# Expert 0 of a mixture of experts taken weight quarter by weight quarter, its down weights and expert 1's first quarter asked for during the output projection

## The edit

On SP, quarter 0 of expert 1 is asked for ahead of the output projection's stores. Down half 0 of expert 0 follows when the first half of w_out has been read for the last tile (`wo_free`), down half 1 when the last tile is done; both stand ahead of the last store to `h_rows`. In the expert loop quarter 0 of expert 2 is asked for as soon as expert 0 has left that quarter. Since `ring_more` lies over buffers of the earlier stages, the x row of the tail tile, the turned rows, the zero row and the counts move to others, and the x row of the tail tile is now loaded last, behind the router bias.

On TensorE expert 0 goes by k on the outside: for k = 0 to 5 all three row groups, then k = 6 and 7 group by group. The gates are turned and picked after k = 3 of all groups, and `pick` for expert 1 stands behind the last group. On VectorE expert 0's group 1 comes ahead of `slot_rows`. The gates' results go to other PSUM banks.

```diff
 def xn(t):
-    return part(QK, D * t, D) if t < 4 else part(VN, 0, D)
+    return part(QK, D * t, D) if t < 4 else part(X1, 0, D)
...
-zrow = part(X1, 0, 512)
-hfT = [part(QI, n * 1024, KD, P) for n in range(2)]
+zrow = part(KI, 0, 512)
+hfT = [part(X1, (2 + n) * D, KD, P) for n in range(2)]
...
-rt_before = part(X1, 3 * D, NTILE + 1, NE)
+rt_before = part(KI, 160, NTILE + 1, NE)
...
+PICKED = 3
...
 # SP
-for t in range(NTILE):
+for t in range(4):
     sp.dma_start(xn(t)[0:TROWS[t]], xnat[...]).then_inc(S["xn_in"], 16)
...
 sp.dma_start(rt_br, b_router.partition_broadcast(P)).then_inc(S["late_in"], 16)
+sp.dma_start(xn(4)[0:TROWS[4]], xnat[4 * P:4 * P + TROWS[4]]).then_inc(S["xn_in"], 16)
+gu_load(0, 1, 1)

 for n, t in enumerate(WO_ORDER):
+    if n == NTILE - 1:
+        sp.wait_ge(S["wo_free"], 1)
+        down_load(0, 0)
+        sp.wait_ge(S["proj_done"], J_WO + NTILE)
+        down_load(1, 0)
     sp.wait_ge(S["dve_taken"], KD + n + 1)
...
 bias_load(0)
-sp.wait_ge(gath[0], 16)
-for c in range(2):
-    down_load(c, 0)
...
-gu_load(0, 1, 1)
+sp.wait_ge(S["gu_free"], 1)
+gu_load(0, 2, 0)
 load(0, 1, 1, whole=False)
-experts(0, 1)
+load(0, 2, 0, whole=False)
+load(0, 3, 1)
+experts(0, 2)
...
 # TensorE
-out_half(n, 0, range(KD))
+out_half(n, 0, range(KD)).then_inc(S["wo_free"], 1)
...
+by_chunk = lead and u == 0
 for k in range(KD):
...
+    if by_chunk and k >= KD - 2:
+        continue
     mm = gu_step(0, u, k)
+    if by_chunk:
+        gu_step(1, u, k)
+        mm = gu_step(2, u, k)
+        if k in (1, 3, 5):
+            mm.then_inc(S["gu_free"], 1)
     if lead and u == 0 and k == 3:
         turn_gates()
         pick_gates_first()
...
+if by_chunk:
+    for g in range(ROUNDS):
+        for k in (KD - 2, KD - 1):
+            mm = gu_step(g, u, k)
+        mm.then_inc(S["round_done"], 1)
+    pick(b * SELS + e + 2, e + 1, 1 - u)
+else:
...
 if lead and u == 0:
     pe.wait_ge(S["gT_done"], 1)
+    pe.wait_ge(S["idx_kept"], 1)
...
 # VectorE, pair
 group(ne, 0)
+if by_chunk:
+    group(ne, 1)
 slot_rows(b * SELS + e + 2, 1 - u, taken=ne + 1, floats=last and u == 0)
-group(ne, 1)
+if not by_chunk:
+    group(ne, 1)
```

More of the change, by code:

```diff
@@ L219, in xn @@
         def xn(t):
-            return part(QK, D * t, D) if t < 4 else part(VN, 0, D)
+            return part(QK, D * t, D) if t < 4 else part(X1, 0, D)
         def hf(t):
-            return part(X2, D * t, D) if t < 4 else part(X1, 512, D)
-        zrow = part(X1, 0, 512)
-        hfT = [part(QI, n * 1024, KD, P) for n in range(2)]
+            return part(X2, D * t, D) if t < 4 else part(X1, D, D)
+        zrow = part(KI, 0, 512)
+        hfT = [part(X1, (2 + n) * D, KD, P) for n in range(2)]
         gffn = part(WR, 0, D)
@@ L309, in build_step @@
         sel_ready sidx_taken sig_done slot5_set slot_ready slots_moved small_in smask_done sq_done sq_sum
-        ss_ready stT_in strip_in may unused_done up_full wide_done gu_free vm_in v_parts vnew_in vtail_out wblk_done
+        ss_ready stT_in strip_in may unused_done up_full wo_free wide_done gu_free vm_in v_parts vnew_in vtail_out wblk_done
         wiT_in wi_moved wo_in wr_scaled wv_in xg_done xn_in xt_ready y_ready y_rest zero_late zi_set
@@ L1304, in turn_gates @@
                 for t in range(4):
-                    pe.matmul(bank(2, P, P * t)[CAP:P], rt_g[:, t, :], ident, start=True, stop=True)
-                pe.matmul(bank(7, P)[CAP:P], rt_g[:, 4, :], ident, start=True, stop=True).then_inc(S["gT_turned"], 1)
+                    pe.matmul(bank(7, P, P * t)[CAP:P], rt_g[:, t, :], ident, start=True, stop=True)
+                pe.matmul(bank(PICKED, P)[CAP:P], rt_g[:, 4, :], ident, start=True, stop=True).then_inc(S["gT_turned"], 1)
             def pick_gates_first():
                 pe.wait_ge(S["gx_ready"], 1)
-                pe.matmul(bank(RANK, NE, NE * NTILE), ones[:, :], rt_before[:, NTILE, :], start=True, stop=True)
+                pe.matmul(bank(PICKED, NE, NE * NTILE), ones[:, :], rt_before[:, NTILE, :], start=True, stop=True)
                 for t in range(NTILE):
-                    mm = pe.matmul(bank(RANK, 4, 200)[0:CAP], cmpm[0][:, t, :], gx[:, t, 0, 3:7], start=(t == 0), stop=(t == NTILE - 1))
+                    mm = pe.matmul(bank(PICKED, 4, 200)[0:CAP], cmpm[0][:, t, :], gx[:, t, 0, 3:7], start=(t == 0), stop=(t == NTILE - 1))
                 mm.then_inc(S["gate_picked"], 1)
@@ L1362, in pair @@
                             pick_gates_first()
-                    mm.then_inc(S["round_done"], 1)
-                    pick(b * SELS + e + 2, e + 1, 1 - u)
+                    if by_chunk:
[5 more added lines that the diff above has]
+                    else:
+                        mm.then_inc(S["round_done"], 1)
+                        pick(b * SELS + e + 2, e + 1, 1 - u)
+                        for k in range(KD):
+                            mm = gu_step(1, u, k)
+                        mm.then_inc(S["round_done"], 1)
+                        for k in range(KD):
+                            mm = gu_step(2, u, k)
+                            if k in (1, 3, 5):
+                                mm.then_inc(S["gu_free"], 1)
+                        mm.then_inc(S["round_done"], 1)
                     if lead and u == 0:
                         pe.wait_ge(S["gT_done"], 1)
[L1367 to L1374, removed]
+                        pe.wait_ge(S["idx_kept"], 1)
                     pe.wait_ge(S["actT_ready"], ne * ROUNDS + 2)
@@ L1636, in add_before @@
                 if n == 0:
+                    for a in range(2):
+                        dve.wait_ge(scat[a], 16)
                     L(dve.tensor_copy(rt_before[:, 1, :], m))
@@ L1722, in gates @@
                 dve.wait_ge(S["gate_picked"], 1)
-                spread_gates(bank(RANK, 3, 200), 0)
-                L(dve.tensor_reduce(rt_cnt[0:1, 0:1], bank(RANK, NE, NE * NTILE)[0:1], AX.X, ALU.max))
+                spread_gates(bank(PICKED, 3, 200), 0)
+                L(dve.tensor_reduce(rt_cnt[0:1, 0:1], bank(PICKED, NE, NE * NTILE)[0:1], AX.X, ALU.max))
                 dve.tensor_copy(cnt_i[0:1, 0:1], rt_cnt[0:1, 0:1]).then_inc(S["cnt_ready"], 1)
                 dve.wait_ge(S["gT_turned"], 1)
-                dve.tensor_copy(back[CAP:P, 0:4, :], bank(2)[CAP:P].rearrange("p (t x) -> p t x", t=4))
-                dve.tensor_copy(back[CAP:P, 4, :], bank(7, P)[CAP:P]).then_inc(S["gT_done"], 1)
+                dve.tensor_copy(back[CAP:P, 0:4, :], bank(7)[CAP:P].rearrange("p (t x) -> p t x", t=4))
+                dve.tensor_copy(back[CAP:P, 4, :], bank(PICKED, P)[CAP:P]).then_inc(S["gT_done"], 1)
                 dve.tensor_copy(iota_row[:, 0:CAP], iota96)
@@ L1790, in group, with pair @@
                 dve.transpose(actT[:, :, GRP * g:GRP * g + GRP], a.rearrange("p (k x) -> p k x", k=KD)).then_inc(S["actT_ready"], 1)
-            def pair(b, i, first=False, last=False):
+            def pair(b, i, first=False, last=False, lead=False):
                 for u in range(2):
@@ L1852, in experts @@
                 dve.wait_ge(S["idx_ready"], b * SELS + 1)
-                keep(0, bank(RANK, 1, 203) if first else bank(6, 1, 406))
-                with dve.Fori(0, NE // 2 - 1 if first else NE // 2) as i:
+                keep(0, bank(PICKED, 1, 203) if first else bank(6, 1, 406))
+                if first:
+                    pair(b, 0, first, lead=True)
+                with dve.Fori(1 if first else 0, NE // 2 - 1 if first else NE // 2) as i:
                     pair(b, i, first)
```

## The computation

```python
xp = xp + merge_branches(...)          # ends in (...) @ w_out, 1024 x 1024
h  = rms_norm(xp, g_ffn)
logits = h @ w_router + b_router       # 32 experts
top_v, top_e = lax.top_k(logits, 4); gates = softmax(top_v)
# for each expert e, over the rows that chose it:
gu   = xe @ w_gu[e] + b_gu[e]          # 1024 x 2048
gate = minimum(gu[:, :1024], 7); up = clip(gu[:, 1024:], -7, 7)
act  = (up + 1) * gate * sigmoid(1.702 * gate)
y   += (act @ w_down[e] + b_down[e]) * gates     # 1024 x 1024
```

## Where the time went without the edit

| what | value |
|---|---|
| median of 3 runs | 1584.45 us (1582.83 to 1587.08) |
| profiled execution, its span | 1586.3 us |
| PE busy / DVE / ACT / POOL | 1548.4 / 792.2 / 277.8 / 187.4 us |
| mean granted TensorE clock | 0.990 |
| bytes by DMA | 509.62 MB, mean 321 GB/s |
| expert weights, w_gu and w_down | 192 transfers of 2048 KB |

### Profiler output for the unedited kernel

One profiled execution on the slowest core, in us unless ns is written; L12 is line 12 of the kernel. 1 busy time (PEld: TensorE's weight loads), 2 busy tenths in 40 slices (PEclk: granted clock), 3 DMA queues, 4 the chain that ended last, 5 costly groups with the idle time before them and its releaser, 6 DMA issues.

```text
span 1586.3 us, 32991 instructions
## 1 busy us (share of the span) xinstructions
PE 1548.4 (98%) x13237; PEld 717.9 (45%) x13237; DVE 792.2 (50%) x2047; ACT 277.8 (18%) x554; POOL 187.4 (12%) x269
## 2 busy tenths in 40 slices
PE   9999999999999999999999999999999999999995
PEld 7677487787745633333333333333333333333331
DVE  4349738605533645444544454445444544454448
ACT  2310020005311112111111121111111111111113
POOL 3634310014200000000000000000000000000000
PEclk9999999999999899999999999999999999999998
DMA  6555755723160599999999999999999999999995
GB/s 240 160 167 187 260 170 174 253 68 125 65 279 27 193 384 417 413 417 410 415 414 416 410 415 415 413 406 416 414 413 403 419 415 415 405 417 415 413 392 199
DMA packets 72618, 509.62 MB, mean 321 GB/s; under 512 B 13482, under 2 KB 13930, under 8 KB 47330
## 3 DMA queue, kind: packets, MB, share of 16 engines
q1 hardware_dynamic: 62298, 489.15, 77.3%
q0 software_dynamic: 10256, 19.61, 3.7%
HBM read 497.51 MB, written 19.88 MB: 326 GB/s over the span
## 4 chain that ended last, share of the span: by engine, by line
PE 70%; DMA 24%; DVE 2%; issue 1%; ACT 1%; POOL 1%; SPq 0%; DVEq 0%; POOLq 0%; ACTq 0%
PE PS L1333 33%; DMA weight_ring<-w_gu 22%; PE PS L938 16%; PE PS L1246 4%; PE PS L1339 3%; PE PS L989 2%; PE PS L1054 2%; PE PS L1345 2%; PE PS L1040 1%; PE PS L1104 1%; PE PS L1003 1%; DVE weight_ring L1844 1%; DMA y_k<-region_x,idx_y 1%; POOL weight_ring L632 1%; PE PS L1290 1%
## 5 line engine op out<-in xcount | busy, mean ns | idle before, releaser
L1333 PE MATMUL PS<-weight_ring,region_experts 128*32 128x512 f32 x5376 | 599.4, 594 | 8.5 <-DMA weight_ring<-w_gu 6.9
L1333 PEld LDWEIGHTS PS<-weight_ring,region_experts 128*32 128x32 f32 x5376 | 170.1, 110 | 404.0 <-issue 365.4
L1778 DVE TENSOR_TENSOR region_experts<-PS,region_w 128x512 f32<-128x512 f32 x96 | 66.4, 692 | 457.2 <-PE PS L1333 457.1
L1339 PE MATMUL PS<-weight_ring,act_turned 128*32 128x512 f32 x2048 | 225.6, 592 | 0.0
L938 PE MATMUL PS<-region_x,region_w 128*128 128x260 f32 (+1 forms) x928 | 209.4, 385 | 1.0 <-DVE region_x L1560 1.0
L938 PEld LDWEIGHTS PS<-region_x,region_w 128*128 128x128 f32 x928 | 175.2, 190 | 33.1 <-issue 4.6
L1769 DVE STREAM_TRANSPOSE region_experts<-region_x 32x256 f32<-32x256 f32 x372 | 161.2, 433 | 4.7
L865 ACT ACTIVATE region_experts<-region_experts 128x256 f32<-128x256 f32 x96 | 40.0, 417 | 627.4 <-DVE region_experts L1780 627.4
L1339 PEld LDWEIGHTS PS<-weight_ring,act_turned 128*32 128x32 f32 x2048 | 66.6, 110 | 153.2 <-issue 153.2
L1345 PE MATMUL PS<-weight_ring,act_turned 128*32 128x256 f32 x2048 | 117.7, 382 | 4.0 <-DVE act_turned L1790 4.0
L670 POOL DMA_INDIRECT y_k<-region_x,idx_y x32 | 30.1, 940 | 677.9 <-ACT region_x L888 580.7
(11 more groups left out here) (282 smaller groups left out, 1131.8 us busy)
## 6 DMA issues: line engine op xcount, KB each, us to landing
weight_ring<-w_gu SPq DMA_DIRECT2D x112, 2048.0 KB, 12.0
weight_ring<-w_down SPq DMA_DIRECT2D x64, 2048.0 KB, 12.4
ring_more<-w_gu SPq DMA_DIRECT2D x16, 2048.0 KB, 21.6
region_w<-w_mt SPq DMA_DIRECT2D x33, 512.0 KB, 3.9
weight_ring<-cache_kT SPq DMA_DIRECT2D x64, 256.0 KB, 4.0
weight_ring<-cache_v SPq DMA_DIRECT2D x64, 256.0 KB, 3.9
weight_ring<-w_out SPq DMA_DIRECT2D x2, 2048.0 KB, 10.1
weight_ring<-y_k SPq DMA_DIRECT2D x2, 2048.0 KB, 13.2
```

Of the source, the lines that this page charges most:

```text
L1333: mm = pe.matmul(bank(g)[GRP * q:GRP * q + GRP], hTe[u][:, k, GRP * g:GRP * g + GRP], weights(k // 2, u)[:, k % 2, SEG * q:SEG * q + SEG], ...
L1339: mm = pe.matmul(bank(3)[GRP * j:GRP * j + GRP], actT[:, kk, GRP * g:GRP * g + GRP], w_dn[:, kk, 512 * h:512 * h + 512], start=(kk == 0), ...
L1778: dve.tensor_tensor(gu, bank(g), b_wide, ALU.add).then_inc(S["biased"], 1)
```

## Expected

TensorE, busy 98% of the span, was taken as the bound. Expert 1 9.1 us later, plus 1.9 low clock, less 0.4 and 0.4, gave +10.2 on the 1584.45 median: 1594.6, given as 1594.5; range 1587 to 1598.5.

## On the chip

New time over old: 1.0056, so slower.

The change made the kernel slower: 1594.11 us (median of 4 runs, 1592.21 to 1595.78) against 1583.94 (4 runs, 1582.83 to 1587.08), a ratio of 1.0056 with a 95% interval of 1.0037 to 1.0075. By the medians that is 10.2 us more. The profiles are of one execution each, that of after the lowest of its four runs, that of before above its median, so their spans differ by only 4.1 (1590.4 and 1586.3). Stretches inside the profiles therefore carry the argument, counted from the first matmul of expert 0.

A forecast was written before the change was run, and what follows sets the result against it.

The forecast's parts named there:

- The start at 535.0: Assumed time of expert 0's first matmul in the changed kernel, with the 0.3 us late tail tile contained in it.
- The first row of the table: Gates read by VectorE in expert 0: forecast at 548.9, after 12 steps of 12.29 us and 1.67 for the gates.
- TensorE's stop ahead of down: Expert 0: the down product needs both row groups, so TensorE stands 2.1 us, from 559.7 to 561.8.
- The standing ahead of expert 1: TensorE waits for expert 1's turned rows: start 9.1 us later, of which 6.7 is standing.
- The gather: Expert 1's row gather: starts 12.8 us later, at 563.2, and takes 10.1 us under load, landing at 573.3.
- the turning: VectorE turns expert 1's gathered rows after they land: 5.35 us, to 578.7.
- The clock at expert 1: Expert 1's first matmuls run at the low clock after the stop: 1.86 us, between 0 and twice that.
- What comes back: Expert 1's last quarter in hand, -0.41 us, and one more expert, -0.4; bound -2.9 for some seven experts.
- The tail tile: Its x row, loaded behind the router bias, comes between 0 and 2 us late; 0.3 taken.
- The head start that lasts: Rival: expert loop runs at 31.37 us, -12.3; 1576.7 with rows in time (chance 0.08), 1583.2 with late rows (0.09).
- TensorE's wait alone: Rival: gather lands as on an idle queue, leaving the 2.1 us stop and possible low clock; 1586.7 to 1588.5, chance 0.13.
- The estimate of 3.8: Gather landing time in us, from 2.0 fixed plus 0.39 MB at half of 436 GB/s; would support the idle-landing rival.

The follow-up runs named there:

- late_pick: Kernel before, with expert 1's pick moved behind the third row group and VectorE's group 1 ahead of the slot rows: 1595.13 us, ratio 1.0078.
- order_only: Kernel before with only TensorE's and VectorE's new order in expert 0, loads and buffers as before: 1594.56 us, ratio 1.0072.
- early_pick_fill: Changed kernel with the pick after k = 5, slot rows ahead of group 0, and 20 unused small matmuls in the stop ahead of down: 1588.6 us.
- gather_first: Changed kernel, but expert 1's quarters 1 to 3 are asked for only when its rows have landed: 1598.87 us, one run.
- early_pick_split: Changed kernel with k = 4 to 7 row group by row group, pick behind group 0, slot rows ahead of group 0: 1587.25 us, ratio 1.0015.
- loads_only: Changed kernel without its new order of expert 0 and without the early request for expert 2's quarter 0: 1585.35 us, ratio 1.0011.
- after_again: Changed kernel, unchanged, run once more on the chip of later runs: 1596.12 us against 1584.63, ratio 1.0067.
- early_pick: Changed kernel with expert 1's pick after k = 5 of all groups and the slot rows ahead of group 0: 1591.07 us, ratio 1.0046.

## Looking back

### Why the prediction was right, and where it missed

The cause and the size were as forecast: +10.2 us forecast, +10.2 by the medians, and late_pick shows that the late pick makes the loss. That both are 10.2 is luck: the interval of the measurement is 5.9 to 11.9 us, and several terms missed, some by up to 2 us, in ways that cancelled. The steps, counted from expert 0's first matmul (forecast at 535.0, measured at 532.97):

| step | forecast | after |
|---|---|---|
| gates read | 13.9 | 12.17 |
| row group 0 on VectorE | 20.9 | 19.27 |
| down starts | 26.8 | 25.38 |
| gather starts | 28.2 | 26.54 |
| rows landed | 38.3 | 36.87 |
| expert 1 starts | 43.8 | 42.44 |

- *The start at 535.0* came 2.0 earlier. That is no gain of the change: late_pick, which has before's loads and layout, starts at 533.59, and order_only at 533.01.
- *The first row of the table* holds the first miss. The forecast kept before's low clock at expert 0's start, 5.34 for 32 matmuls. In this execution 96 matmuls took 10.51, which is full clock. It comes and goes between executions: 12.20 for the same 96 in early_pick_fill and gather_first. Since the forecast set it against the same 1.86 in before, the difference wasn't hurt. All rows of the table keep this lead, 1.4 to 1.7.
- *TensorE's stop ahead of down* was 2.49 for a forecast 2.1. What the forecast left out is the low clock behind it: 64 matmuls of down took 566.90 - 558.35 = 8.55 from start to start where before took 6.87, so 1.7 more, a term that the sum had at nothing.
- *The standing ahead of expert 1* was 4.85 for a forecast 6.7, for that very reason: down took 1.7 longer, under the wait for the rows. The rows set the start of expert 1, so the sum held. The sum was robust here; the split into its stops was not.
- *The gather*: 10.33 for a forecast 10.1, and the turning 5.37 for 5.35. In order_only and early_pick_split it was 11.5 and 12.1, over the maximum of the earlier trace rows.
- *The clock at expert 1*: eight steps took 584.12 - 575.41 = 8.71 against 6.95, so 1.76 for a forecast 1.86.
- *What comes back*: expert 1 needed 608.51 - 575.41 = 33.10, less 1.76 is 31.34, the 31.37 of an expert that waits for no weights, so its -0.41 came. Expert 2 has its weight piece again, 598.43. From expert 1's start to the last 128 matmuls of the chain the profiles give 1503.48 - 575.41 = 928.07 against 1498.83 - 569.72 = 929.11, so with the clock taken off 2.8 us came back, near the bound of -2.9 and not the 0.8 taken. I can't put that down to the head start: by the picks, the mean period of the 29 experts after is 31.69, but also 31.73 in order_only, which has no early loads, 31.79 in loads_only, which has them, and 31.78 in after_again, which is the same kernel. Single executions differ by that much, 0.09 x 29 = 2.6 us.
- *The tail tile*, taken as 0.3 late, was not late; that term was 0.

*The rivals.* The head start that lasts falls: loads_only, with 1585.35, is not faster, and no weight is loaded from 582 to 595 (583 to 598 in the forecast). TensorE's wait alone falls with the landing of 10.33. The estimate of 3.8 beside it went wrong in the share, and in the start: the gather's first packet moved 4.2 us after the issue. Packets of the gather's queue (q0) and of the weights' (q1) from 564 to 566 in after, with megabytes and share of the engines:

```profile
q1 hardware_dynamic: 31, 0.51, 79.6%
q0 software_dynamic: 32, 0.13, 20.6%
```

The two queues moved nearly as many packets, 32 and 31, but a packet of the gather is 4 KB and one of the weights 16 KB: the gather gets a fifth of the bytes, not a half. The Trainium skill, "DMA: Bandwidth & Descriptors", section "Queues, rings and completion order", says that an engine takes a whole packet from one queue before it turns to the next. If these are the packets that the profile counts, the rows agree with it, and the half in that estimate took turns for shares of bytes.

*Open*: in which stage four of the five runs of early_pick lose the 3 to 7 us by which they lie above its profiled one, when the stretch in that profile accounts for 4.2 us of loss; and whether the loads cost anything within 0.23%.

### What to carry to other kernels

When a loop is turned inside out so that a weight is released earlier, look at what hung on the first result and not only at the weight: here an index list for the next expert went some 13 us back (its gather starts 26.54 us after expert 0, in place of 546.79 - 533.01 = 13.78 in loads_only), and with it a gather that the reordered matmuls could no longer cover. Price a small transfer at the load of the moment at which it will start: the same gather took 4.2 us on an empty queue and 9.9 to 12.1 beside the weights. A stop of TensorE can have a second price, the low clock behind it (1.7 to 2.8 us here); put what the next stage needs (the pick) as early as its inputs allow, and split the last steps by group so that VectorE can follow.

### What the runs showed of the hardware

- Every stop of 2.49 to 2.75 us ahead of expert 0's down was followed by a long first row (8.77 in after, order_only, early_pick and gather_first, 8.45 in after_again; 7.05 to 7.07 at full clock), that of 0.91 in early_pick_split by none (7.07). The length of a stop does not decide it alone: one of 2.82 in gather_first was followed by full clock (1.92 for 16 matmuls), and so was one of 3.27 in the last expert of after (at 1560.37, 3.66 for the 64 of `down_rest`). At expert 0's start the same stop of 0.90 was followed by full clock in seven profiles and by the low one in three (before, early_pick_fill, gather_first).
- Load delays a gather twice: its packets share with the weights (a fifth of the bytes, above), and the first one comes later. In after no packet of it moved before 563.7, 4.2 us after the start of its issue, and in gather_first, with nothing else moving, the first came at most 1.7 us after (563.7, issue at 561.97). What holds the first one back under load stays open.
